# A decoder step with expert retrieval: conv taps in two accumulators, queries block by block, late products spread out

**Profile.** The page is one execution under the profiler, slowest core; times in us unless marked ns, Lnnn a source line. Parts: engine busy times, 40 slices in busy tenths (PEclk is TensorE's granted clock), DMA queues, the critical chain, the costliest instruction groups (busy, mean ns, idle before and its releaser), DMA issues.

```text
span 3383.5 us, 25895 instructions
## 1 busy us (share of the span) xinstructions
PE 2791.2 (82%) x7017; PEld 1284.8 (38%) x7017; DVE 2221.3 (66%) x5506; ACT 835.6 (25%) x2010; POOL 2102.8 (62%) x2238
## 2 busy tenths in 40 slices
PE   8788988798789978888888877789878877778768
PEld 7664443343234334444444433233323333223222
DVE  8846867987766656766666656556566667555443
ACT  2142332332122212222222213222222322112212
POOL 2524656676766666666666666666666666666663
PEclk9999999899999999999989988899998999999999
DMA  5227999999999999999999999999999999999995
GB/s 147 57 94 264 380 348 370 349 390 374 371 363 388 390 372 375 371 374 370 371 376 380 361 386 381 367 374 365 371 374 363 372 372 377 362 367 372 374 367 203
DMA packets 388084, 1165.84 MB, mean 345 GB/s; under 512 B 35769, under 2 KB 113161, under 8 KB 387941
## 3 DMA queue, kind: packets, MB, share of 16 engines
q0 software_dynamic: 304128, 1107.43, 86.0%
q1 hardware_dynamic: 83280, 55.92, 5.6%
q10 hardware_dynamic: 533, 0.83, 0.1%
HBM read 1158.88 MB, written 5.15 MB: 344 GB/s over the span
## 4 chain that ended last, share of the span: by engine, by line
PE 26%; POOL 16%; DVE 15%; issue 13%; DMA 12%; another core or an unknown queue 10%; ACT 3%; DVEq 0%; ACTq 0%; POOLq 0%
PE ex_acc L1547 18%; DMA ex_u_row<-in_u_tab_dram,ex_eidx 8%; POOL ex_v_row L1007 8%; POOL ex_u_row L1007 8%; DVE ex_u_row L1654 6%; DMA ex_v_row<-in_v_tab_dram,ex_eidx 4%; PE ex_q L1286 3%; ACT ex_diag L1113 1%; PE ex_q L1337 1%; PE ex_turn L1337 1%; DVE m_mix L1724 1%; DVE ex_same L1597 1%; DVE ex_same L1593 1%; DVE ex_top_at L1573 1%
## 5 line engine op out<-in xcount | busy, mean ns | idle before, releaser
L1547 PE MATMUL ex_acc<-ex_v_row,ex_diag 128*128 128x512 f32 (+1 forms) x4176 | 2029.4, 633 | 506.8 <-issue 196.5
L1654 DVE CUSTOM_DVE_ANT_0 ex_u_row<-ex_u_row,ex_xn 128x1024 f32<-128x1024 f32 x1056 | 1268.1, 1218 | 803.2 <-DMA ex_u_row<-in_u_tab_dram,ex_eidx 648.3
L1547 PEld LDWEIGHTS ex_acc<-ex_v_row,ex_diag 128*128 128x128 f32 (+1 forms) x4176 | 799.1, 199 | 1639.9 <-issue 1412.0
L1007 POOL DMA_INDIRECT ex_v_row<-in_v_tab_dram,ex_eidx x1024 | 978.9, 956 | 697.7 <-issue 264.8
L1007 POOL DMA_INDIRECT ex_u_row<-in_u_tab_dram,ex_eidx x1024 | 975.8, 953 | 416.7 <-issue 289.3
L1113 ACT ACTIVATE ex_diag<-m_ident,ex_coef 128x128 f32<-128x128 f32 x1024 | 340.9, 394 | 705.1 <-issue 278.6
L1286 PE MATMUL ex_q<-m_mix,m_wq 128*128 128x384 f32 (+3 forms) x832 | 238.1, 439 | 2.3 <-PEq L86 1.9
L1286 PEld LDWEIGHTS ex_q<-m_mix,m_wq 128*128 128x128 f32 x832 | 141.4, 191 | 99.2 <-issue 62.7
L1202 ACT ACTIVATE ex_hact<-ex_hdot 128x16 f32<-128x16 f32 x66 | 14.3, 217 | 528.4 <-issue 270.9
L668 DVE SCALAR_TENSOR_TENSOR fr_mix<-fr_ufull,m_taps,fr_mix 128x256 f32<-128x256 f32 (+2 forms) x150 | 101.0, 673 | 4.9
L1040 ACT COPY ex_qT<-ex_q 128x384 f32<-128x384 f32 (+3 forms) x52 | 22.3, 430 | 329.8 <-remote 241.0
(11 more groups left out here) (346 smaller groups left out, 1952.5 us busy)
## 6 DMA issues: line engine op xcount, KB each, us to landing
m_wq<-in_w_q_dram SPq DMA_DIRECT2D x32, 512.0 KB
ex_u_row<-in_u_tab_dram,ex_eidx POOLq DMA_INDIRECT x1024
ex_v_row<-in_v_tab_dram,ex_eidx POOLq DMA_INDIRECT x1024
fr_w<-in_w_in_dram SPq DMA_DIRECT2D x12, 512.0 KB, 4.2
m_wq<-in_w_in_dram SPq DMA_DIRECT2D x12, 512.0 KB
m_wq<-in_w_out_dram SPq DMA_DIRECT2D x8, 512.0 KB
m_mix<-in_w_ple_gate_dram SPq DMA_DIRECT2D x8, 512.0 KB
out_y_prompt_dram<-m_wq SPq DMA_DIRECT2D x7, 512.0 KB
```

Source lines behind the costliest of these rows:

```text
L1007: pool.indirect_dma_start(out=row[:, :], out_offset=None, in_=table, in_offset=bass.IndirectOffsetOnAxis(ap=picks(b)[:, k:k + 1], axis=0)) ...
L1547: last = nc.tensor.matmul(acc[0:rows(t), half, :], diag[:, tensor_sums(n) % DIAGS, 0:rows(t)], v_row[n % V_RING][:, half * HALF_D:(half + ...
L1654: nc.vector.tensor_tensor_reduce(out=u_row[n % U_RING][:, :], in0=u_row[n % U_RING][:, :], in1=xn[:, :], scale=1.0, scalar=0.0, op0=ALU.mu ...
```

**Old kernel.**

| what | before |
|---|---|
| time, median of 3 runs (lowest to highest) | 3391.59 us (3389.32 to 3394.72) |
| the profiled execution, its span in the trace | 3385.42 us, 3383.5 us |
| TensorE matmul busy | 2791.2 us (82%) |
| VectorE busy | 2221.3 us (66%) |
| GpSimd busy | 2102.8 us (62%) |
| ScalarE busy | 835.6 us (25%) |
| gathers' DMA queue | 1107.43 MB, 86.0% of 16 engines |
| all DMA | 1165.84 MB, mean 345 GB/s |

**Task.**

```python
def conv_module(z, prefix, w_dw, b_dw, ln_g, ln_b):
    val, gt = z[..., :D_CONV], z[..., D_CONV:]
    u = val * jax.nn.sigmoid(gt)
    full = jnp.concatenate([prefix, u], axis=1)
    y = lax.conv_general_dilated(full, w_dw[:, None, :], window_strides=(1,), padding='VALID',
                                 dimension_numbers=('NWC', 'WIO', 'NWC'),
                                 feature_group_count=D_CONV) + b_dw
    y = jax.nn.silu(layernorm(y, ln_g, ln_b))
    return y, full[:, -CONV_STATE:]
...
        q = (xk @ w_q).reshape(TOK_BLOCK, PEER_HEADS, 2, D_HALF)
        s = jnp.einsum('thpc,hpkc->thpk', q, sub_keys).astype(jnp.float32)
        sv, si = lax.top_k(s, PEER_TOPK)
        cand = (sv[:, :, 0, :, None] + sv[:, :, 1, None, :]).reshape(TOK_BLOCK, PEER_HEADS, -1)
        cand_idx = (si[:, :, 0, :, None] * N_KEYS + si[:, :, 1, None, :]).reshape(TOK_BLOCK, PEER_HEADS, -1)
        top_s, top_j = lax.top_k(cand, PEER_TOPK)
        eidx = jnp.take_along_axis(cand_idx, top_j, axis=-1)
        gate = jax.nn.softmax(top_s, axis=-1)
        u = u_tab[eidx]
        v = v_tab[eidx]
        h = jax.nn.gelu(jnp.einsum('td,thkd->thk', xk, u).astype(jnp.float32))
        coef = (gate * h).astype(xk.dtype)
        return jnp.einsum('thk,thkd->td', coef, v)
...
```

**Patch.** In the convolution VectorE does all 512 columns of every chunk. Even taps go to one accumulator, odd taps to another; a tap waits for the tap before the last one instead of the last one, and one addition joins the two. The share of GpSimd is gone.

In the experts phase two units open instead of the first six of the old order: each is one head's two halves for the first tile alone. Six units instead of twelve run ahead of block 0; the others follow two to a block. A block's ranks are made one block ahead instead of two, at step 4 instead of 8, and picks come at steps 0 and 2 of blocks 1 to 8 instead of 4 and 6 of blocks 0 to 7. Four weight loads of 512 KB are added, as two heads' queries are now made in two parts. The scores have five buffers instead of two and a held set.

The late products move from blocks 4 to 9, in fixed places, to blocks 5 to 12, with their own two PSUM banks, which were those of the token transposes; the late steps behind them and the late queries come a block or more later. The block's tokens for the dots are read from SBUF instead of from a PSUM transpose. In blocks 14 to 29, 56 of the V rows are added on VectorE instead of TensorE, into the tokens directly.

```diff
+    def but_one(self, ins):
+        self.n += 1
+        ins.then_inc(self.sem, 1)
+        if self.n > 1:
+            self.eng.wait_ge(self.sem, self.n - 1)
+
+    def all(self):
+        self.eng.wait_ge(self.sem, self.n)
...
-            def share_of_taps():
-                u, tap = mix[:, DC - 1, SHARED:SA], M.taps[:, MC - 1, :]
-                for k in range(TAPS):
-                    src, scaled_src = ufull[:, SHARED + k:SA + k], windows[k % 2][:, 0:SA - SHARED]
-                    if k == 0:
-                        nc.gpsimd.tensor_scalar(u, src, tap[:, 0:1], tap[:, TAPS:TAPS + 1], ALU.mult, ALU.add).then_inc(share_conved, 1)
-                    else:
-                        chain.step(nc.gpsimd.tensor_scalar(scaled_src, src, tap[:, k:k + 1], None, ALU.mult))
-                        pool.wait_ge(share_conved, k)
-                        nc.gpsimd.tensor_tensor(u, u, scaled_src, ALU.add).then_inc(share_conved, 1)
...
             def prompt_taps(c, lo, hi, closing):
-                u, tap = mix[:, MC + c, lo:hi], M.taps[:, c, :]
+
+                even, odds, tap = mix[:, MC + c, lo:hi], odd[:, lo:hi], M.taps[:, c, :]
                 for k in range(TAPS):
-                    src = ufull[:, lo + k:hi + k]
-                    if closing and k in (2, 4, 6):
-                        sample_taps(c, k // 2 - 1)
+                    src, out = ufull[:, lo + k:hi + k], odds if k % 2 else even
+                    if closing and k in (4, 6, 8):
+                        sample_taps(c, k // 2 - 2)
                     if k == 0:
-                        ins = nc.vector.tensor_scalar(u, src, tap[:, 0:1], tap[:, TAPS:TAPS + 1], ALU.mult, ALU.add)
+                        chain.but_one(nc.vector.tensor_scalar(out, src, tap[:, 0:1], tap[:, TAPS:TAPS + 1], ALU.mult, ALU.add))
+                    elif k == 1:
+                        chain.but_one(nc.vector.tensor_scalar(out, src, tap[:, 1:2], None, ALU.mult))
                     else:
-                        ins = nc.vector.scalar_tensor_tensor(out=u, in0=src, scalar=tap[:, k:k + 1], in1=u, op0=ALU.mult, op1=ALU.add)
-                    if closing and k == TAPS - 1:
-                        dve.wait_ge(tap_order, 3 * c + 3)
-                        ins.then_inc(conved, 1)
-                    else:
-                        chain.step(ins)
+                        chain.but_one(nc.vector.scalar_tensor_tensor(out=out, in0=src, scalar=tap[:, k:k + 1], in1=out, op0=ALU.mult, op1=ALU.add))
+                chain.all()
+                ins = nc.vector.tensor_tensor(even, even, odds, ALU.add)
+                if closing:
+                    dve.wait_ge(tap_order, 3 * c + 3)
+                    ins.then_inc(conved, 1)
+                else:
+                    chain.step(ins)
...
-                prompt_taps(c, 0, SA if c < MC - 1 else SHARED, True)
+                prompt_taps(c, 0, SA, True)
...
-AHEAD = 2
+AHEAD = 1
...
-HEAD_TILE, OTHERS, ALL_FOUR = range(0, 1), range(1, A_TILES), range(0, A_TILES)
-FIRST = [(0, HEAD_TILE), (1, HEAD_TILE), (2, HEAD_TILE), (0, OTHERS), (1, OTHERS), (3, HEAD_TILE), (2, OTHERS), (3, OTHERS)]
-FIRST += [(half, ALL_FOUR) for half in range(4, HALVES)]
-N_FIRST = len(FIRST)
+HEAD_FIRST = 2
+ALONE = HEAD_FIRST
+JOINT = HALVES - 2 * HEAD_FIRST
+OTHERS = 2 * HEAD_FIRST
+N_FIRST = ALONE + JOINT + OTHERS
 UNITS = N_FIRST + 2 * HALVES
-EARLY = 12
-HELD = (3, 4, 6, 7)
-PASSED = [s for s in range(UNITS) if s not in HELD]
-PICK_ORDER = [0, 1, 2, 5] + list(range(8, N_FIRST)) + list(HELD) + list(range(N_FIRST, UNITS))
-PICKED = {s: n + 1 for n, s in enumerate(PICK_ORDER)}
+EARLY = 6
+SCORES = 5
 HALF_D = D // 2
-LATE_ORDER = (("val", 0), ("gate", 0), ("val", 1), ("gate", 1), ("pool", 0), ("pool", 1), ("val", 2), ("gate", 2),
-              ("pool", 2), ("pool", 3), ("val", 3), ("gate", 3))
-LOADS_IN, LOADS_OUT = HALVES, HALVES + len(LATE_ORDER)
+ROW_LAG = 4
...
+KEEP_AT = {(0, 6): 1, (1, 6): 2, (2, 6): 3, (30, 8): 4, (38, 8): 5, (46, 8): 6, (54, 8): 7, (62, 8): 8}
...
-LATE_OPEN = ((6, 0), (7, 0), (9, 0), (11, 0))
-LATE_GATE = ((6, 5), (7, 5), (9, 5), (11, 5))
-LATE_POOL = ((7, 10), (8, 0), (9, 10), (10, 0))
-FIRST_TAP = 6 * TOPK + 6
...
+LATE_PRODUCT = {(5, 14): (0, 0), (6, 1): (0, 1), (6, 4): (1, 0), (6, 7): (1, 1), (7, 3): (2, 0), (7, 7): (2, 1),
+                (7, 11): (3, 0), (8, 2): (3, 1), (8, 13): (4, 0), (9, 1): (4, 1), (9, 5): (5, 0), (9, 9): (5, 1),
+                (9, 12): (6, 0), (10, 1): (6, 1), (10, 13): (7, 0), (11, 1): (7, 1), (11, 4): (8, 0), (11, 7): (8, 1),
+                (11, 11): (9, 0), (11, 14): (9, 1), (12, 6): (10, 0), (12, 9): (10, 1), (12, 12): (11, 0), (12, 15): (11, 1)}
+WEIGHTS_AT = {(5, 9): 0, (6, 0): 1, (6, 10): 2, (7, 1): 3, (8, 6): 4, (9, 0): 5, (9, 8): 6, (10, 6): 7, (11, 0): 8, (11, 6): 9,
+              (12, 2): 10, (12, 8): 11}
+LATE_OPEN = ((8, 0), (9, 10), (11, 10), (13, 2))
+LATE_GATE = ((8, 5), (9, 15), (11, 15), (13, 7))
+LATE_POOL = ((10, 6), (12, 6), (13, 12), (14, 6))
+FIRST_TAP, PAIRED = 8 * TOPK + 6, 3 * TAPS
...
 def unit(s):
 
+    if s < ALONE:
+        return [(2 * s, 2 * s, 0, P), (2 * s + 1, 2 * s + 1, 0, P)], [(2 * s, 0), (2 * s + 1, 0)]
+    if s < ALONE + JOINT:
+        half = OTHERS + s - ALONE
+        return [(half, half, 0, SA)], [(half, t) for t in range(0, A_TILES)]
     if s < N_FIRST:
-        half, tiles = FIRST[s]
-        return half, half, tiles[0] * P, tiles
+        half = s - ALONE - JOINT
+        return [(HALVES + half, half, P, SA - P)], [(half, t) for t in range(1, A_TILES)]
     half, sub = divmod(s - N_FIRST, 2)
-    return LOADS_Q + half, half, 3 * sub * P, range(A_TILES + 3 * sub, A_TILES + 3 + 2 * sub)
+    tiles = range(A_TILES + 3 * sub, A_TILES + 3 + 2 * sub)
+    return [(LOADS_Q + half, half, 3 * sub * P, 3 * P if sub == 0 else P + TS)], [(half, t) for t in tiles]
...
-def vector_units(b):
-    if b < (N_FIRST - 8) // 2:
-        return 8 + 2 * b, 9 + 2 * b
-    if b < N_FIRST // 2 - 2:
-        return HELD[2 * b - 12], HELD[2 * b - 11]
-    s = N_FIRST + 2 * (b - LATE_QUERIES - 2)
-    return (s, s + 1) if N_FIRST <= s < UNITS else ()
-
-
-def product_at(b, k):
-
-    if 4 <= b < 4 + len(LATE_ORDER) // 2 and k in (4, 7, 10, 13):
-        return divmod((b - 4) * 4 + (k - 4) // 3, 2)
-    return None
-
-
-VECTOR_KS = {PROMPT_BLOCKS: (2, 5, 8, 11, 14), PROMPT_BLOCKS + 1: (1, 3, 5, 7, 9, 11, 13)}
+def vector_unit(b):
+    if 1 <= b < 1 + (N_FIRST - ALONE) // 2:
+        return ALONE + 2 * (b - 1)
+    return N_FIRST + 2 * (b - LATE_QUERIES - 2) if LATE_QUERIES + 2 <= b < LATE_QUERIES + 2 + HALVES else None
+
+
+VECTOR_KS = {b: (3, 9) for b in range(14, 18)}
+VECTOR_KS.update({b: (1, 4, 7, 10) for b in range(18, 30)})
+VECTOR_KS.update({PROMPT_BLOCKS: (2, 5, 8, 11, 14), PROMPT_BLOCKS + 1: (1, 3, 5, 7, 9, 11, 13)})
...
-        score, held = ph.sb("score", [P, 2, A_TILES, NKEYS]), ph.sb("held", [P, len(HELD), len(OTHERS), NKEYS])
+        score = ph.sb("score", [P, SCORES, A_TILES, NKEYS])
...
-        late_bank = [s_ps, q_ps]
+        late_bank = [turn[:, 0:4, :].rearrange("p c e -> p (c e)"), turn[:, 4:8, :].rearrange("p c e -> p (c e)")]
...
+                if b < PROMPT_BLOCKS:
+                    tokens = kept(blocks[b][0])
+                    dve.wait_ge(v_added, vector_sums(n))
+                    ins = nc.vector.scalar_tensor_tensor(out=tokens, in0=v_row[n % V_RING][:, :].rearrange("p (c e) -> p c e", c=DC),
+                                                         scalar=coef[b % 2][:, k:k + 1], in1=tokens, op0=ALU.mult, op1=ALU.add)
...
-            pick(0)
-            pick(1)
-            dve.wait_ge(picked, 2)
-            rank_tile(0)
-            pick(2)
-            pick(5)
-            dve.wait_ge(picked, 4)
-            rank_tile(1)
+            for head in range(HEAD_FIRST):
+                pick(head)
+                dve.wait_ge(picked, head + 1)
+                rank_tile(head)
...
-                    dve.wait_ge(x_turned, t + 1)
-
                     dve.wait_ge(h_kept, t + 1)
                     if b:
+
                         dve.wait_ge(dotted, TOPK * b)
-                    nc.vector.scalar_tensor_tensor(out=xn[:, :], in0=flat(turn[:, :, :]), scalar=rstd[:, root(t):root(t) + 1], in1=g_ffn[:, :],
-                                                   op0=ALU.mult, op1=ALU.mult).then_inc(x_scaled, 1)
+                    source = kept(t) if t < N_TILES else few_x[:, :, :]
+                    nc.vector.scalar_tensor_tensor(out=xn[:, :].rearrange("p (c e) -> p c e", c=DC), in0=source, scalar=rstd[:, root(t):root(t) + 1],
+                                                   in1=g_ffn[:, :].rearrange("p (c e) -> p c e", c=DC), op0=ALU.mult, op1=ALU.mult).then_inc(x_scaled, 1)
                     dve.wait_ge(x_scaled, t + 1)
...
-                    if k == 4 and picks_now:
-                        pick(picks_now[0])
-                    if k == 6 and picks_now:
-                        pick(picks_now[1])
```

(131 more changed lines are left out.)

82 lines of the change are left out of this document (39 added, 43 removed).

**Forecast.** It took the DMA engines as busy from the page's fourth slice on, with the gathers setting the pace. Terms of 16 + 22 + 4 = 42 us off 3391.6 gave a forecast of 3348 us, range 3318 to 3374.

**Outcome.** The edit cost 2.7% of the run time.

The changed kernel took 3486.16 us (median of 8 runs, 3469.99 to 3498.05), the kernel before 3396.58 us in the same comparison (8 runs, 3389.32 to 3401.34): a ratio of 1.0266, 95% interval 1.0241 to 1.0292. It is slower by 2.7%, about 90 us. The profiled execution took 3481.86 us, its span is 3480.1 us; TensorE matmuls are busy 2733.7 us (before 2791.2), VectorE 2288.8 (2221.3), GpSimd 2087.1 (2102.8).

A forecast was written before the change was run, and what follows sets the result against it.

The forecast's parts named there:

- the front: Layer norm before the gathers: without GpSimd's share of the last chunk, the mean's second half comes near 155 instead of 171.5, 16 us.
- the first gathers: First 16 U gathers, ahead of the full stream: about 40 us instead of 66, up to 26 off, counted as 22.
- the work moved inside the stream of gathers: Inside the blocks: later moves to VectorE and the spread of the late products, counted as a gain of 4 us.
- The way to slower that was named: First dozen blocks: ranks one block ahead, behind two picks, starve GpSimd about 4 us each; near 3400 us; slower overall 0.05.
- the 20 us for the landing and the first dots: First 16 U gathers: some 20 us allowed beside the 1.25 us spacing of a free issue, within the about 40.

**Why the prediction was wrong.**

The forecast was 3348 us, 42 us faster: 16 us from the front, 22 from the first gathers, 4 from the work moved inside the stream of gathers. The kernel became 2.7% slower.

**Main cause.** In blocks 23 to 30 a block takes 57.3 us instead of 46.4, 88 us in all, because two parts of the change together hold the ring of V rows, the seven buffers into which GpSimd gathers the rows of the second table. VectorE's first pick of a block (the best scores of one half of a head) now stands ahead of the previous block's coefficients, which come 15.9 us after that block's activation (ScalarE's Gelu) instead of 5.1, so TensorE's V products start late. The V rows given to VectorE are added only behind the second pick and the ranking. GpSimd issues all gathers in order, so each late release of a V row stops the U gathers as well, and the DMA share falls from 0.99 to 0.81. With the picks moved behind the coefficients in blocks 23 to 37 and nothing else changed, a block takes 46.3 us, and the ratio to the kernel before falls from 1.0266 to 0.9960. With the rows put back on TensorE and the picks left early it takes 49.4 us, ratio 1.0065. With both undone it takes 45.9 us, ratio 0.9921. Neither part alone costs that much there: against the kernel with both undone it is 0.4 us a block for the rows, 3.5 for the picks, 11.4 together. Another 18 us are lost in blocks 31 to 37, where no V rows are on VectorE; with the picks moved a block there takes 47.2 us instead of 50.0 (before 47.5). Blocks 14 to 22 had lost 14 us ahead of that: in blocks 18 to 22 the rows behind the ranking cost about 2 us each without any pick, and what costs 8 us in blocks 14 to 17 is open.

**The step that failed** is the sentence that work shifted between engines inside the stream should matter less, since the gathers set the pace, and the 4 us counted as a gain for it "for a DMA share of 0.97". The step took the DMA engines to stay the limit wherever the work stands, and had no term for the moment at which a V row's buffer comes free. In place of a gain of 4 us the runs showed a loss of about 116 us: the ratio is 1.0266 with the two parts and 0.9921 without them. It was above all the place in VectorE's order that counted, not the work: with the rows added two steps earlier, the same work on the same engine, the ratio was 1.0099.

**The way to slower that was named** was a clump of picks and ranking that starves GpSimd, with about 4 us lost in each of the first dozen blocks. The clump was right; the blocks and the buffer were not. The same two picks move in blocks 23 to 38 as well, and there the loss came. In blocks 1 to 8 a block takes 49.4 us against 48.7 before, and the coefficients come 5.3 us after the activation, against 4.3 before. Ranks were never late: GpSimd waited for VectorE's ranks once, at the first gather of all. It was the release of V rows.

**The front** was right: 16 us forecast, and the first query starts 19.2 us earlier. Not for the taps, though, which end 3.5 us earlier (151.9 and 155.4 us, with the joining addition), but because the mean no longer waits for GpSimd.

**The first gathers** were mis-sized both ways. The first 16 take 25 us instead of 66, better than the 40 forecast; no row of the trace showed the 20 us for the landing and the first dots in that 40, and one stop of 3.87 us was left in their place. But the activation of block 0 gains only 9 us beyond the front's 19, because ScalarE and TensorE stood still for about 18 us at 241 to 259 us. In block 2 another 9 us go (55.5 us against 46.4), by block 13 the whole lead is 20 us, and with both faulty parts undone the kernel is 0.8% or 27 us faster than before: the front and little more. Whether the rest of the start was lost to that stop or to the queries that came back into the blocks is open.

**What to carry to other kernels.**

When work moves to an engine with idle time, price the moment at which its buffers come free in that engine's order, not its busy time; a ring that an in-order issuer shares with another stream stops both. What releases others (coefficients, the last reader of a ring buffer) goes ahead of what only feeds a later block, such as picks that are ranked several blocks on. Two parts that each cost little can cost much where they stand in one queue, so try them apart and together.

**What the runs showed of the hardware.**

**VectorE stops behind its own signals while gathers are under way.** In block 26 of the changed kernel VectorE's reciprocal ended at 1516.37 us; the instruction that waited for its signal alone, on VectorE itself, started at 1521.44, and the records show the signal at 1521.42. Counted over the whole run are VectorE's instructions that wait only for signals of VectorE, by the number of gathers under way when the engine fell idle, and those of them with more than 1 us of idle time ahead:

| gathers under way | under 1 | 1 to 2 | 2 to 3 | 3 to 4 | 4 and more |
|---|---|---|---|---|---|
| before | 0 of 38 | 0 of 105 | 6 of 354 | 22 of 415 | 21 of 189 |
| after | 0 of 110 | 1 of 124 | 21 of 310 | 25 of 394 | 18 of 201 |

These stops add up to 119 us before, 191 us in the changed kernel and 93 us with the picks behind the coefficients. The stop of 18 us in block 0, of ScalarE behind TensorE's signal, fell where about five were under way; VectorE stood for 8.89 us in the same stretch. A pick is a chain of short dependent instructions, and at the head of a block, where three or more gathers were under way, it ran into such stops. In blocks 23 to 30 VectorE's waits of the changed kernel hold lines like this one, with no releaser named; with the picks behind the coefficients no such line is left in that stretch, only waits ahead of dots:

```profile
DVE ex_coef L1647 <- remote: 32.0, 7, 5.8
```

That the depth causes the stops is not shown: it is a correlation in the records, the depth was not varied by itself, and what holds the signals is open. The records hold only 1628 of the changed kernel's 2790 signals of VectorE, so how late a signal was can be told only from the instruction that waits for it.

**Taps and GpSimd.** The taps of the last chunk, timelines of VectorE and GpSimd:

```profile
141.18 0.74 DVE L666 SCALAR_TENSOR_TENSOR fr_odd<-fr_ufull,m_taps,fr_odd 128x512 f32<-128x512 f32 x1
141.84 1.83 DVE L666 SCALAR_TENSOR_TENSOR fr_mix<-fr_ufull,m_taps,fr_mix 128x512 f32<-128x512 f32 x1
```
```profile
141.35 1.77 POOL L301 TENSOR_TENSOR m_hT<-m_hT,fr_xT 128x544 f32<-128x544 f32 x1 [1.97 <-ACT fr_xT L377]
```

A tap that starts beside an addition on GpSimd takes 1.67 to 1.83 us, the others 0.74; the one shown ends 0.55 us after the addition. Eight taps of this chunk are slowed so, by about 8.5 us in all; in the kernel before GpSimd was busy with its share of the taps at that time. The Trainium skill, page "SBUF — State Buffer", section "Who interferes with whom", says that a VectorE instruction with two SBUF inputs contends with a GpSimd instruction that reads SBUF; this trace agrees, with 1.83 us instead of 0.74. Taps in two accumulators follow each other by 0.66 us; in the kernel before, with each waiting for the last, 16 taps of 512 columns took 12.56 us, 0.785 us each. The Trainium skill, page "VectorE: DVE Perf Modes", section "The DRAIN you can't avoid", reports for eight tensor copies that a semaphore after each cost nothing extra. For these taps that does not hold: the wait for the instruction just ahead cost about 0.12 us a tap.
